# Differential attention in a two-block kernel: the score products issued at another place of TensorE's program, and the copies of the turned weights shared by two engines

## The diff under test

The scores of unit u move from slot u-1 to the head of slot u. TensorE's order in a slot becomes: scores of unit u, values of unit u-2, turns of unit u-1, output turn of unit u-11. The first group of each unit's turned weights is still copied by ScalarE; the second group, which units with t of 4 or more have, is copied by VectorE after it has squared the rows of unit u-2 and before it scales unit u-11. The one semaphore for copies becomes two, one for each copying engine.

```diff
+    by_dve = [(g - max(f for f in first_group if f <= g)) % 2 for g in range(len(groups))]
+    copied = lambda n, side: by_dve[:n].count(side)
...
+                kept = (kept_act, kept_dve)
...
                 @block.tensor
                 def _(pe):
-                    def score(u):
-                        n, t = units[u]
-                        w = (t + 1) * P
-                        for c in range(0, w, HALF):
-                            wd = min(HALF, w - c)
-                            for m in range(2):
-                                rows = slice(m * DQK, (m + 1) * DQK)
-                                last = nc.tensor.matmul(T.ps[2 * m + c // HALF][:, 0:wd], qk[rows, n, t * P:(t + 1) * P],
-                                                        qk[rows, DH + n, c:c + wd], start=True, stop=True)
-                        last.then_inc(scores_made, 1)
-
-                    score(0)
                     for u in range(U + LAG):
+                        if u < U:
+                            n, t = units[u]
+                            w = (t + 1) * P
+                            if u >= 1:
+                                pe.wait_ge(logits_made, 2 * u)
+                            for c in range(0, w, HALF):
...
+                            last.then_inc(scores_made, 1)
                         if 2 <= u < U + 2:
                             v = u - 2
                             n, t = units[v]
-                            pe.wait_ge(kept, first_group[v + 1])
+                            for side in range(2):
+                                if copied(first_group[v + 1], side):
+                                    pe.wait_ge(kept[side], copied(first_group[v + 1], side))
...
-                        if u + 1 < U:
-                            pe.wait_ge(logits_made, 2 * u + 2)
-                            score(u + 1)
                         if 1 <= u <= U:
                             v = u - 1
                             pe.wait_ge(mixed, v + 1)
                             for g in range(first_group[v], first_group[v + 1]):
                                 k0, cnt = groups[g]
                                 if g >= 2:
-                                    pe.wait_ge(kept, g - 1)
+                                    pe.wait_ge(kept[by_dve[g - 2]], copied(g - 1, by_dve[g - 2]))
...
+                def copy_turned(eng, v, side):
+                    for g in range(first_group[v], first_group[v + 1]):
+                        if by_dve[g] == side:
+                            k0, cnt = groups[g]
+                            if v >= 2:
+                                eng.wait_ge(pv_made, v - 1)
+                            eng.wait_ge(turned, g + 1)
+                            dst = attn_t[:, v % 2, k0 * P:(k0 + cnt) * P]
+                            if side == 0:
+                                nc.scalar.activation(dst, T.ps[4 + g % 2][:, 0:cnt * P], ACT.Copy).then_inc(kept_act, 1)
+                            else:
+                                nc.vector.tensor_copy(dst, T.ps[4 + g % 2][:, 0:cnt * P]).then_inc(kept_dve, 1)
...
                 @block.scalar
...
                         if 1 <= u <= U:
-                            v = u - 1
-                            for g in range(first_group[v], first_group[v + 1]):
...
-                                act.wait_ge(turned, g + 1)
-                                nc.scalar.activation(attn_t[:, v % 2, k0 * P:(k0 + cnt) * P], T.ps[4 + g % 2][:, 0:cnt * P], ACT.Copy
-                                                     ).then_inc(kept, 1)
+                            copy_turned(act, u - 1, 0)
...
                 @block.vector
...
+                        if 1 <= u <= U:
+                            copy_turned(dve, u - 1, 1)
                         if 3 <= u < U + 3 and (u - 3) % NT == NT - 1:
```

More of the change, by code:

```diff
@@ L1241, in diff_attention @@
             mean_sq, ratio = small[:, 8, :], small[:, 9, :]
-            with stage(nc, "scores_made", "logits_made", "max_made", "probs_made", "inverted", "weighed", "mixed", "turned", "kept",
-                       "pv_made", "o_kept", "squared", "mean_made", "rooted", "root_inverted", "scaled", "back_turned",
+            with stage(nc, "scores_made", "logits_made", "max_made", "probs_made", "inverted", "weighed", "mixed", "turned", "kept_act",
+                       "kept_dve", "pv_made", "o_kept", "squared", "mean_made", "rooted", "root_inverted", "scaled", "back_turned",
                        "out_made", "masked", "bias_even", "bias_odd") as (
-                    block, scores_made, logits_made, max_made, probs_made, inverted, weighed, mixed, turned, kept, pv_made,
+                    block, scores_made, logits_made, max_made, probs_made, inverted, weighed, mixed, turned, kept_act, kept_dve, pv_made,
                     o_kept, squared, mean_made, rooted, root_inverted, scaled, back_turned, out_made, masked, bias_even, bias_odd):
+                kept = (kept_act, kept_dve)
                 bias_in = (bias_even, bias_odd)
@@ L1264, in _ @@
                 def _(pe):
-                    def score(u):
-                        n, t = units[u]
-                        w = (t + 1) * P
-                        for c in range(0, w, HALF):
-                            wd = min(HALF, w - c)
-                            for m in range(2):
-                                rows = slice(m * DQK, (m + 1) * DQK)
-                                last = nc.tensor.matmul(T.ps[2 * m + c // HALF][:, 0:wd], qk[rows, n, t * P:(t + 1) * P],
-                                                        qk[rows, DH + n, c:c + wd], start=True, stop=True)
-                        last.then_inc(scores_made, 1)
-                    score(0)
-                    for u in range(U + LAG):
+                    for u in range(U + LAG):
+                        if u < U:
[4 more added lines that the diff above has]
+                            for c in range(0, w, HALF):
+                                wd = min(HALF, w - c)
+                                for m in range(2):
+                                    rows = slice(m * DQK, (m + 1) * DQK)
+                                    last = nc.tensor.matmul(T.ps[2 * m + c // HALF][:, 0:wd], qk[rows, n, t * P:(t + 1) * P],
+                                                            qk[rows, DH + n, c:c + wd], start=True, stop=True)
+                            last.then_inc(scores_made, 1)
                         if 2 <= u < U + 2:
@@ L1326, in _ @@
                         if 1 <= u <= U:
-                            v = u - 1
-                            for g in range(first_group[v], first_group[v + 1]):
-                                k0, cnt = groups[g]
-                                if v >= 2:
-                                    act.wait_ge(pv_made, v - 1)
-                                act.wait_ge(turned, g + 1)
-                                nc.scalar.activation(attn_t[:, v % 2, k0 * P:(k0 + cnt) * P], T.ps[4 + g % 2][:, 0:cnt * P], ACT.Copy
-                                                     ).then_inc(kept, 1)
+                            copy_turned(act, u - 1, 0)
                         if 2 <= u < U + 2 and (u - 2) % NT == NT - 1:
```

## The program it belongs to

```python
def block(q0, q1, mask):                       # one of 8 query blocks, keys 0..q1
    bias = rel_bias[_t5_bucket(dist)].transpose(0, 3, 1, 2)[:, :, None]
    logits = jnp.einsum('bhmqd,bhmkd->bhmqk', q[:, :, :, q0:q1], k[:, :, :, :q1]) * scale + bias
    probs = _masked_softmax(logits, mask)
    attn = probs[:, :, 0] - lam_full * probs[:, :, 1]
    return jnp.einsum('bhqk,bhkd->bhqd', attn.astype(v.dtype), v[:, :, :q1])
o = _causal_blocks(block, S)
o = _rmsnorm(o, subln, eps=1e-5) * (1 - lambda_init)
```

## Baseline

| what | before |
|---|---|
| time, median of 3 | 5803.46 us (5801.86 to 5805.49) |
| profiled execution | 5801.86 us, span 5800.0 us |
| TensorE busy in the span | 4973.6 us (86%) |
| VectorE, ScalarE busy | 1681.9 us (29%), 1308.9 us (23%) |
| the changed loop, first scores to last output copy | about 1870 to 2044 us of the span |
| busy from 1870 to 2035 us | TensorE 127.04, VectorE 103.74, ScalarE 97.69 us of 165 |

### Its profile

The page is one execution under the profiler, slowest core; times in us unless marked ns, Lnnn a source line. Parts: engine busy times, 40 slices in busy tenths (PEclk is TensorE's granted clock), DMA queues, the critical chain, the costliest instruction groups (busy, mean ns, idle before and its releaser), DMA issues. The chain is left out here.

```text
span 5800.0 us, 68474 instructions
## 1 busy us (share of the span) xinstructions
PE 4973.6 (86%) x27313; PEld 2658.2 (46%) x27313; DVE 1681.9 (29%) x3062; ACT 1308.9 (23%) x2074; POOL 551.3 (10%) x443
## 2 busy tenths in 40 slices
PE   6688888887989778999989778787888886999898
PEld 2254564532644533444434326556656632444344
DVE  5433243203611611111100145444515612111101
ACT  2222122102410611222200113222214402222100
POOL 0020121100010010000000013222200002000000
PEclk9898888898999889999999889888989998999999
DMA  3501101110021021111033111111010001111111
GB/s 76 81 18 33 31 7 34 34 44 11 1 74 47 33 87 33 36 40 36 29 113 107 42 39 38 43 43 40 7 39 1 1 29 33 40 36 40 31 40 52
DMA packets 301970, 232.18 MB, mean 40 GB/s; under 512 B 30771, under 2 KB 266982, under 8 KB 301670
## 3 DMA queue, kind: packets, MB, share of 16 engines
q1 hardware_dynamic: 301706, 228.40, 14.0%
HBM read 203.69 MB, written 24.67 MB: 39 GB/s over the span
## 5 line engine op out<-in xcount | busy, mean ns | idle before, releaser
L624 PE MATMUL psum<-ffn_in,up_slots 128*128 128x512 f32 x2816 | 1212.9, 594 | 54.3 <-DMA up_slots<-in_w_up_dram 35.8
L624 PEld LDWEIGHTS psum<-ffn_in,up_slots 128*128 128x128 f32 x2816 | 536.4, 191 | 730.8 <-issue 730.8
L661 DVE SCALAR_TENSOR_TENSOR conv<-u,conv_cols_a,conv 128x1024 f32<-128x1024 f32 x88 | 113.0, 1284 | 983.3 <-ACT conv L643 983.3
L438 PE MATMUL psum<-hidden,w_slots 128*128 128x512 f32 x704 | 305.1, 596 | 16.7 <-DMA w_slots<-in_w_down_dram 16.7
L2248 PE MATMUL psum<-hidden,w_slots 128*128 128x512 f32 x704 | 306.3, 596 | 9.6 <-DMA w_slots<-in_ffn_w_down_dram 9.6
L640 ACT ACTIVATE u<-psum 128x512 f32<-128x512 f32 x176 | 105.1, 597 | 892.8 <-PE psum L624 892.8
L2774 PE MATMUL psum<-h,w_slots 128*128 128x512 f32 (+1 forms) x576 | 219.7, 542 | 38.3 <-issue 36.1
L675 POOL TENSOR_TENSOR hidden<-conv 128x1024 f32 x44 | 103.1, 2343 | 1317.5 <-DVE conv L665 1317.5
L438 PEld LDWEIGHTS psum<-hidden,w_slots 128*128 128x128 f32 x704 | 134.7, 191 | 187.1 <-issue 169.6
L2248 PEld LDWEIGHTS psum<-hidden,w_slots 128*128 128x128 f32 x704 | 133.9, 191 | 176.7 <-issue 166.8
L1532 PE MATMUL psum<-x,w_slots 128*128 128x512 f32 x384 | 175.4, 620 | 34.1 <-issue 23.8
(11 more groups left out here) (552 smaller groups left out, 7504.7 us busy)
## 6 DMA issues: line engine op xcount, KB each, us to landing
mod_slots<-in_w_mod_dram SPq DMA_DIRECT2D x12, 2048.0 KB, 8.1
up_slots<-in_ffn_w_up_dram SPq DMA_DIRECT2D x44, 512.0 KB, 3.8
up_slots<-in_w_up_dram SPq DMA_DIRECT2D x44, 512.0 KB, 3.9
w_slots<-in_w_in_dram SPq DMA_DIRECT2D x38, 512.0 KB, 5.0
w_slots<-in_ffn_w_down_dram SPq DMA_DIRECT2D x8, 1408.0 KB, 12.4
w_slots<-in_w_down_dram SPq DMA_DIRECT2D x8, 1408.0 KB, 7.0
rows_in<-in_x_dram SPq DMA_DIRECT2D x16, 512.0 KB, 3.6
gate_w<-in_w_in_dram SPq DMA_DIRECT2D x16, 512.0 KB, 6.0
```

Source lines behind the costliest of these rows:

```text
L438: last = nc.tensor.matmul(T.ps[2 * s + j][:, :], slots[:, s, k, :], rhs(k)[:, j * HALF:(j + 1) * HALF], start=(k == 0), stop=(k == kt - 1))
L624: last = nc.tensor.matmul(T.ps[b][:, :], slots[:, q, k, :], h[:, k, j * HALF:(j + 1) * HALF], start=(k == 0), stop=(k == KD - 1))
L661: nc.vector.scalar_tensor_tensor(out=conv[:, q, :], in0=u[:, q, first:first + S], scalar=conv_w[first][:, bass.ds(col, 1)], in1=conv[:, q, :],
```

## On the chip

Slower: a run takes 1.0% more time than it did.

| what | before | after |
|---|---|---|
| time, median | 5802.66 us | 5860.20 us (5855.17 to 5863.89) |
| ratio, 95% interval | | 1.0101 (1.0087 to 1.0115): slower by 1.0% |
| profiled execution, span | 5801.86, 5800.0 us | 5859.76, 5858.0 us |
| TensorE busy | 4973.6 us (86%) | 4996.6 us (85%) |
| VectorE, ScalarE busy | 1681.9, 1308.9 us | 1690.3, 1304.2 us |

The change made the kernel 57.5 us slower. The last line of the table holds all of it: 209.0 less 151.3 is 57.7 us, so nothing outside the loop has to be explained. The work itself did not grow by that: VectorE is busy 8.4 us more, ScalarE 4.7 us less, and TensorE, with the same instructions, 23.0 us more.

What follows compares the result with a forecast made beforehand. The loop, about 164 us, was taken as a ring of engines handing over, none busy. 38 us lost in 32 units, less 7 and 3, gave 28 us slower: 5831 us, 80% range 5813 to 5850.

Steps and rivals of the forecast that it cites:

- 28 us: Whole changed loop: the kernel was forecast to become slower by this much, after all losses and set-offs.
- what stands in the line: Loop slots: logits, mix, turns, VectorE's copy, scaling, output turn and next scores follow one another, 8.08 us against 5.20.
- the gain that was swallowed: TensorE's values in the loop: most of their 20.5 us of waits for copies of turned weights would be covered.
- the price of the line: Slot shown: 4.07 us logits to turns, 0.88 turns, 1.99 scores, plus copy 0.49, scaling 0.28, output turn 0.37.
- The sum: Slot shown: durations of everything in the line add to 8.08 us, against 5.20 before.
- the 0.49 of the sum: VectorE's copy of turned weights in the slot shown, about 0.49 us, taken from ScalarE's row.
- the 2.9 us: Slot shown: 2.9 us longer after the change, 8.08 us against 5.20.
- 1.2 us as the mean: Loss per slot, shrinking to about nothing at t of 0 to 2: 38 us in 32 units.
- The set-off of 7 us for the early slots: First eleven slots: no scaling and no output turn, 0.65 us each, so 7 us less loss.
- table loads gave back 3 us: Loop: waits for table loads, now beside the chain, may return 3 us.

## Review

### Why the prediction's direction was right and its size wrong

**The main cause.** The change put TensorE's scores of a unit (one head and one query block t) behind its turns of the unit two before, which are the transposes of the mixed weights, and behind an output turn, the last transpose of rows of a still older unit. The turns wait for VectorE's mix, which in VectorE's order follows the logits of the unit between; the output turn waits for VectorE's scaling, and VectorE's next logits wait for the scores. What had run beside each other became one line through two engines. With the scores moved and every copy left on ScalarE the kernel took 5862.49 us, 1.0107 times the kernel before; with only the copies shared it took 5809.31 us, 1.0015 times. So the move makes the whole loss of 57.5 us, and the copies shift it by little: without the moved scores they cost 9.7 us, with them nothing that can be seen. 28 us were forecast.

**Right: what stands in the line.** The prediction named logits, mix, turns, VectorE's copy, scaling, output turn and scores as one line, and the trace after shows these in that order (the turns are those of the unit two before the scores, where the prediction said the unit before): VectorE's wait for the scores went from 2.8 to 71.3 us, TensorE's for the mix from 5.9 to 52.9. That the output turn stands in it was tested: put behind the scores, it made the changed kernel 34 us faster (5825.96 us).

**Right: the gain that was swallowed.** The prediction said that the 20.5 us which TensorE's values waited for the copies would be mostly covered. They fell to 3.0 us. No gain shows in the time: a slot, the time from one unit's logits to the next one's, now has the length of the line.

**Wrong: the price of the line, by TensorE's clock.** The prediction added durations of one slot of the trace before (the last head's, from t of 6 to t of 7), in which the scores took 1.99 us and the turns 0.88. TensorE paused at most 0.5 us at a time in it, and the granted clock was 1.00 from 2010 to 2020 us. The sum was 8.08 us for this slot; it took 10.31. Logits to turns was 3.80 (forecast 4.07, read off a slot in which the turns did not wait for the mix but stood behind the scores), turns to next scores 2.72 (2.02), and scores to next logits 3.79 (1.99). Of the last, the scores took 3.60, near twice their time at the full clock. The copy in this slot is of 256 columns and took 0.42 us; the 0.49 of the sum was the row of a 384-wide one.

After the change TensorE waited 2.68 us for the mix in this slot, and over whole stretches of the later heads the granted clock was 0.50, 1.2 GHz. The run that tells the clock from the line put matmuls of constants into that wait in five units of each head: they change no order and can only delay the turns, yet the time fell by 15 us to 5845.18, the granted clock rose from 0.71 to 0.84 between 1930 and 1990 us, and the 512-wide scores went from 44.2 to 37.3 us busy. The Trainium skill tells of a kernel that waits some 3 to 5 us for DMA in every tile ("TensorE: Matmul & The Clock Gate", section on HAM oscillation: each tile then begins slow). Here the waits were shorter, at most 2.9 us, and for VectorE, and the scores were slow all the same in the later heads, 3.60 us against 1.99.

So some 12 to 15 of the 29.5 us between forecast and measurement are shown to be the clock. More of them may be: in that run the largest units still had their scores at 3.48 to 3.65 us in three heads of four. In the one slot ahead of the last head's largest unit the scores ran at the full clock (1.77 us), and the slot took 7.29 us, against 8.91 in the changed kernel and 4.73 before. The line with every part in it cost 2.6 us there, close to the 2.9 us that the prediction had for the slot behind it, and the clock another 1.6.

**Wrong: the mean over the slots.** The prediction let a loss of 2.9 us shrink to about nothing at t of 0 to 2, took 1.2 us as the mean, and set off 10 us for early slots and table loads: 28 us. Measured, the loss is 0.15 to 0.56 us in the three smallest slots, 1.5 at t 3 to 4, 2.5, 3.9 and 4.2 in the next three, and 1.45 where t goes from 7 back to 0, where the prediction had about nothing: 57.7 us over 31 slots, 1.86 each. The set-off of 7 us for the early slots was of the right kind (the first head, with no output turn, lost 10.4 us, the others 13.4, 18.5 and 15.4); that table loads gave back 3 us is shown by no run. The top that the mean was taken from was too low, for the reason above.

**What the 57.5 us are made of.** With the output turn out of the line and the matmuls of constants in the wait, the kernel took 5816.44 us, 16 us above the kernel before (1.0028, 1.0017 to 1.0038). In that kernel logits, mix, turns and scores still stand in one line, at a granted clock of 0.86 to 0.94 from 1870 to 2040 us, so the 16 us are put down to it, with the covered copy waits taken off; no run separates them further. The rest, 41 to 44 us, is the output turn's place and the clock, and these two can't be parted cleanly: the output turn's wait is itself one of the pauses in which the clock is lost. With the output turn put behind the scores and nothing else changed the kernel took 34 us less; by busy time and waits, as an estimate, some 20 of these are the wait and the turn, and some 12 are scores and turns that ran faster. That a run with the clock held at full through the whole loop would confirm the 28 us forecast is not shown; with the matmuls of constants alone the mean clock was 0.84 to 0.87, no lower than the 0.80 to 0.86 of before, and the kernel was still 45.6 us slower than the kernel before timed with it.

### What to carry to other kernels

In a loop that several in-order engines share, go round it once for each engine and ask what the moved instruction now stands behind: work that was issued one unit early is free only as long as nothing that waits for the other engine is ahead of it. Do not price such a line only with TensorE's durations from a slot in which it hardly paused: here the same scores took 1.99 us at the full clock and up to 3.8 at half, and which they got differed from head to head. Work the sum out at both, and look at the granted clock of the stretch first. A short tail operation with a wait of its own, here a 0.4 us output turn, belongs behind the instructions that others wait for.

### What was not expected of the hardware

Adding 160 records of matmuls on constants, 23.1 us busy, made the changed kernel 15 us faster, because they lay in waits and raised the granted clock. Pauses of some 1.6 us and shorter ones, in slots of 6 to 8 us, went with stretches at 0.50 in which TensorE was busy 8.12 of 10 us; the busy share gave no hint of it, the granted clock did. In the first head, without output turns, a longer pause, of 2.67 us, went with 0.98, so the length of the pauses is not the whole of it, and what else decides is not shown. More of the added matmuls (280 records, 38.7 us busy) left the clock (0.84 from 1930 to 1990 us in both) and the gain about where they were.
